# Packing a two-part stationary operand into one matmul, and a mean by two fp32r matmuls in place of one fp32

### What does this kernel compute?

```python
proj = h @ w_in[l]
q_a, f_a, i_a, g_a, q_b, k_b, v_b, f_b = jnp.split(proj, split_points, axis=-1)   # f_b: (1, 256, 8)
...
logf = jax.nn.log_sigmoid(f_logit.astype(jnp.float32) + gate_bias.astype(jnp.float32))
...
# hgrn2_mixer, o: (1, 8 heads, 256, 128)
o = gla_chunkwise(qh, kh, vh, jnp.log(f))
o = o * lax.rsqrt(jnp.mean(o * o, axis=-1, keepdims=True) + EPS) * norm_gain.astype(jnp.float32)
```

### What was edited?

The low part of the forget weights moves into columns 64 to 111 of the same 128-column operand whose columns 0 to 47 hold the high part. One matmul per k tile then gives all products: rows 0 to 47 of the result are the high part's, rows 64 to 111 the low part's. ScalarE copies the latter's product with the high part of the activations to partitions 0 to 47 (`fe`), and VectorE adds it in. For the mean, `meanw` is copied to an fp32r matrix once, ScalarE and VectorE split each head's squares into two fp32r parts, and two fp32r matmuls sum them.

```diff
+        meanr = sb("meanr", [P, P], F32R)
...
+        SQ_HI, SQ_LO = at("square_hi", 192, [P, SLOT], F32R), at("square_lo", 152, [P, SLOT], F32R)
...
-        fwhi = at("fwhi", 176, [P, KT, P], F32R)
-        fwlo = at("fwlo", 184, [P, KT, P], F32R)
+        fw = at("fw", 176, [P, KT, P], F32R)
+        fwhi, fwlo = fw[:, :, 0:6 * HH], fw[:, :, 64:64 + 6 * HH]
...
-            pool.memset(fwhi[:, :, :].bitcast(F32), 0.0).then_inc(fw_zero, 1)
-            pool.memset(fwlo[:, :, :].bitcast(F32), 0.0).then_inc(fw_zero, 1)
+            pool.memset(fw[:, :, :].bitcast(F32), 0.0).then_inc(fw_zero, 1)
...
             for k in range(KT):
-                pe.matmul(TB[:, :], fwhi[:, k, :], ahl[:, k, :, :], start=k == 0, stop=False)
-                last = pe.matmul(TB[:, 0:TOK], fwlo[:, k, :], ah[:, k, :], start=False, stop=k == KT - 1)
+                last = pe.matmul(TB[:, :], fw[:, k, :], ahl[:, k, :, :], start=k == 0, stop=k == KT - 1)
...
-                        pe.wait_ge(r_sq, 2 * (b + 1))
-                        pe.matmul(XP[b], meanw[:, :], KE[:, b * 512:(b + 1) * 512], start=True, stop=True)\
-                            .then_inc(r_stat, 1)
+                        w = slice(b * 512, (b + 1) * 512)
+                        pe.wait_ge(r_sql, 2 * (b + 1))
+                        pe.matmul(XP[b], meanr[:, :], SQ_HI[:, w], start=True, stop=False)
+                        pe.matmul(XP[b], meanr[:, :], SQ_LO[:, w], start=False, stop=True).then_inc(r_stat, 1)
...
             split(act, True, 0)
+            act.activation(meanr[:, :], meanw[:, :], ACT.Copy)
             split(act, True, 1)
...
+                if m == 0:
+                    act.wait_ge(fg_done, 1)
+                    act.activation(fe, TB[64:64 + FR, 0:TOK], ACT.Copy).then_inc(fg_rest, 1)
...
                     act.activation(head(KE, h), head(OUT, h), ACT.Square).then_inc(r_sq, 1)
+                    act.wait_ge(r_sq, h + 1)
+                    act.activation(head(SQ_HI, h), head(KE, h), ACT.Copy).then_inc(r_sqh, 1)
...
-                    dve.wait_ge(fg_done, 1)
                     dve.wait_ge(fb_loaded, 96)
+                    dve.wait_ge(fg_rest, 1)
                     dve.tensor_scalar(fx, TB[0:FR, 0:TOK], fbias[0:FR, 0:1], None, ALU.add).then_inc(fg_bias, 1)
                     dve.wait_ge(fg_bias, 1)
-                    dve.tensor_tensor(fx, fx, TB[0:FR, TOK:2 * TOK], ALU.add).then_inc(fg_seq, 1)
+                    dve.tensor_tensor(fx, fx, TB[0:FR, TOK:2 * TOK], ALU.add).then_inc(fg_bias, 1)
+                    dve.wait_ge(fg_bias, 2)
+                    dve.tensor_tensor(fx, fx, fe, ALU.add).then_inc(fg_seq, 1)
...
+                h = step - 2
+                if 0 <= h < HH:
+                    dve.wait_ge(r_sqh, h + 1)
+                    dve.tensor_tensor(head(SQ_LO, h), head(KE, h), head(SQ_HI, h).bitcast(F32), ALU.subtract).then_inc(r_sql, 1)
```

More of the change, by code:

```diff
@@ L190, in program @@
         fw_loaded, fb_loaded, fw_hi, fw_lo = sem("fw_loaded"), sem("fb_loaded"), sem("fw_hi"), sem("fw_lo")
-        fg_done, fg_seq, fg_act, fw_zero = sem("fg_done"), sem("fg_seq"), sem("fg_act"), sem("fw_zero")
+        fg_done, fg_rest, fg_seq, fg_act, fw_zero = sem("fg_done"), sem("fg_rest"), sem("fg_seq"), sem("fg_act"), sem("fw_zero")
         sel_seq, gate_seq, fg_bias = sem("sel_seq"), sem("gate_seq"), sem("fg_bias")
@@ L196, in program @@
                                                        sem("r_kv"), sem("r_state"), sem("r_o"), sem("r_oev"))
+        r_sqh, r_sql = sem("r_square_hi"), sem("r_square_lo")
         r_sq, r_stat, r_ln, r_rstd, r_seq, r_hi, r_lo = (sem("r_sq"), sem("r_stat"), sem("r_ln"), sem("r_rstd"),
@@ L1132, in _ @@
             act.wait_ge(fw_loaded, 16)
-            act.wait_ge(fw_zero, 2)
+            act.wait_ge(fw_zero, 1)
             for j in range(6):
```

### What does the profiler show before the change?

How to read it: one execution, slowest core, us unless ns; L and a number is a source line. 1 busy time by engine, 2 the same in 40 slices (tenths; PEclk the granted TensorE clock), 3 DMA queues, 4 the chain that set the end, 5 groups by cost and what they waited for, 6 DMA issues and landing times.

```text
span 2032.0 us, 24665 instructions
## 1 busy us (share of the span) xinstructions
PE 2001.1 (98%) x10731; PEld 1718.2 (85%) x10731; DVE 1239.0 (61%) x1105; ACT 866.2 (43%) x806; POOL 21.8 (1%) x62
## 2 busy tenths in 40 slices
PE   7999999999999999999999999999999999999998
PEld 6888988888888888888888888888878888888886
DVE  6665556655666664456666545657865864566665
ACT  5444344445544443334444435343434433344542
POOL 2000000000000000000000000000000000000000
PEclk9999999999999999999999999999999999999999
DMA  9756455475565655565555666745485655554552
GB/s 340 233 167 186 125 167 165 153 264 193 189 206 174 199 185 189 187 198 194 187 186 194 250 209 202 233 150 183 154 328 186 218 186 189 185 157 150 195 199 88
DMA packets 295000, 393.22 MB, mean 194 GB/s; under 512 B 6414, under 2 KB 225355, under 8 KB 293227
## 3 DMA queue, kind: packets, MB, share of 16 engines
q1 hardware_dynamic: 292032, 365.19, 55.4%
q0 software_dynamic: 2400, 26.28, 3.3%
q10 hardware_dynamic: 459, 0.16, 0.0%
HBM read 383.22 MB, written 8.39 MB: 193 GB/s over the span
## 4 chain that ended last, share of the span: by engine, by line
PE 94%; DVE 3%; ACT 1%; issue 1%; DMA 1%; SPq 0%; DVEq 0%; ACTq 0%
PE G L383 37%; PE G L387 18%; PE G L428 11%; PE G L430 11%; PE G L429 11%; PE SB L687 1%; DVE hl_ring L353 1%; ACT hl_ring L350 1%; PE OB L708 1%; DMA xt<-in_x 1%; DVE ytmp L634 0%; PE G L450 0%; PE G L449 0%; PE G L448 0%; DVE ringscr L1655 0%
## 5 line engine op out<-in xcount | busy, mean ns | idle before, releaser
L353 DVE TENSOR_TENSOR hl_ring<-raw,hl_ring 128x2048 fp32r<-128x2048 f32 (+1 forms) x348 | 784.0, 2256 | 522.5 <-ACT hl_ring L350 522.0
L350 ACT ACTIVATE hl_ring<-raw 128x2048 fp32r<-128x2048 f32 (+1 forms) x348 | 655.1, 1886 | 589.4 <-PE G L430 309.4
L383 PE MATMUL G<-ahl,hl_ring 128*128 128x512 f32 x2112 | 666.0, 397 | 0.0
L387 PEld LDWEIGHTS G<-ahl,hl_ring 128*128 128x128 f32 x2112 | 397.3, 188 | 93.0
L387 PE MATMUL G<-ahl,hl_ring 128*128 128x256 f32 x2112 | 415.3, 278 | 0.0
L383 PE MATMUL G<-ops,hl_ring 128*128 128x512 f32 x1216 | 384.7, 398 | 1.3 <-DVE hl_ring L353 1.3
L383 PEld LDWEIGHTS G<-ahl,hl_ring 128*128 128x128 f32 x2112 | 321.9, 189 | 0.8 <-issue 0.5
L387 PEld LDWEIGHTS G<-ops,hl_ring 128*128 128x128 f32 x1216 | 228.7, 188 | 53.5
L387 PE MATMUL G<-ops,hl_ring 128*128 128x256 f32 x1216 | 239.3, 278 | 0.0
L383 PEld LDWEIGHTS G<-ops,hl_ring 128*128 128x128 f32 x1216 | 185.6, 189 | 1.8 <-DVE hl_ring L353 1.5
L428 PE MATMUL G<-hl_ring,hhl 128*128 128x512 f32 x352 | 137.1, 390 | 0.0
(11 more groups left out here) (335 smaller groups left out, 1726.5 us busy)
## 6 DMA issues: line engine op xcount, KB each, us to landing
raw<-in_w_in SPq DMA_DIRECT2D x120, 1024.0 KB, 5.4
raw<-in_w_out SPq DMA_DIRECT2D x48, 1024.0 KB, 5.2
raw<-in_w_ffn_gate SPq DMA_DIRECT2D x44, 1024.0 KB, 5.1
raw<-in_w_ffn_up SPq DMA_DIRECT2D x44, 1024.0 KB, 5.1
raw<-in_w_ffn_down SPq DMA_DIRECT2D x40, 1024.0 KB, 5.2
raw<-in_w_kv_shared SPq DMA_DIRECT2D x24, 1024.0 KB, 5.2
raw<-in_w_mem_kv SPq DMA_DIRECT2D x16, 1024.0 KB, 5.1
ahl<-memop_scratch POOLq DMA_DIRECT2D x2, 4096.0 KB, 15.0
```

The source lines that it names most:

```text
L350: eng.activation(hi[:, s, 0:size], raw[:, r, 0:size], ACT.Copy).then_inc(hi_ready, 1)
L353: eng.tensor_tensor(lo[:, s, 0:size], raw[:, r, 0:size], hi[:, s, 0:size].bitcast(F32), ALU.subtract).then_inc(lo_ready, 1)
L383: eng.matmul(G[:, 2 * pair + b, :], hi[:, s, w], p.rhs(k), start=first and q == 0, stop=False)
L387: last = eng.matmul(G[:, 2 * pair + b, 0:TOK], lo[:, s, w], p.rhs(k)[:, 0, :], start=False, stop=final and q == len(ks) - 1)
```

### How long did it take before?

| | |
|---|---|
| time, median of 3 | 2033.76 us (2032.54 to 2034.07) |
| the profiled execution: time, span | 2033.74 us, 2032.0 us |
| granted TensorE clock | 0.997 of full speed |
| busy, share of the span: TensorE, VectorE, ScalarE, GpSimd | 98%, 61%, 43%, 1% |
| chain that ended last | TensorE 94%, VectorE 3%, ScalarE 1%, issue 1%, DMA 1% |
| TensorE busy in 137.2 to 142.9 us (forget logits) | 5.70 of 5.70 us |
| TensorE busy in 143.0 to 187.0 us (`in_i`) | 44.00 of 44.00 us |
| TensorE busy in 237.3 to 239.8 us (one step of the recurrence) | 2.50 of 2.50 us |
| TensorE busy in 273.1 to 276.6 us (mean of the squares) | 3.50 of 3.50 us |

### What was predicted before the run?

TensorE, busy for 98% of the span, was taken to bound the kernel. Savings of 1.92 us (forget logits) and 1.58 us (mean), together 3.50 us, with added work hidden, gave 2030.3 us, range 2028.8 to 2032.3 us.

### Did it help?

Run time stayed within half a per cent, down by 0.18%.

The changed kernel took 2030.39 us (median of 14 runs, 2028.65 to 2032.26), the kernel before 2033.90 us (14 runs, 2032.54 to 2034.93). The ratio is 0.9982, with a 95% interval of 0.9974 to 0.9989: 3.5 us or 0.18% faster, which is clear of zero and just inside the 0.2% bound. The profiled execution took 2030.76 us, with a span of 2029.0 us; the one before had 2032.0 us.

The account below looks back on a forecast made before the run.

Parts of the forecast that it names:

- The forget logits: Forget block on TensorE: 32 matmuls taking 5.65 us become 16 fp32r matmuls taking 3.73 us, 1.92 us saved.
- The mean: Mean on TensorE: four fp32 matmuls, 3.44 us, become eight fp32r matmuls, 1.86 us, 1.58 us saved.
- The added work: ScalarE's copy and VectorE's subtraction delay the next weights' split 0.4 to 0.8 us a step, within 10 us of slack.
- Passing on to the end: Stages after the edits: bound by TensorE too, so nothing should take the 3.50 us gain back.
- The strongest way to a slower kernel: Recurrence: copy and subtraction on TensorE's path add 6.7 us, giving 2037 us; slower by over 0.2% had chance 0.04.
- a gain of more than 0.2%: Whole kernel: needs 4.07 us saved, somewhat more than the sum of both edits; chance 0.25.

### Why was the prediction right?

The forecast was 2030.3 us, with a range of 2028.8 to 2032.3 us; the changed kernel took 2030.39 us, against 2033.90 us before.

**The main cause.** TensorE's own stream sets the time here, and the change takes 3.57 us out of it: 1.99 us in the forget logits and 1.58 us in the mean. With both blocks repeated eight times, the kernel before and the changed one were 29.4 us apart, against 8 x 3.57 = 28.6 us from the trace of the single blocks. That the medians give 3.51 us, almost exactly the 3.50 us of the forecast, is in part luck: their interval is 2.2 to 5.3 us. What bears the forecast out is the length of the two blocks in the traces.

**The forget logits.** The forecast was that the block goes from 5.65 to 3.73 us, by counting 16 matmuls of 512 columns at 0.233 us, the spacing of the weight tiles behind the block. It took 3.66 us, 0.229 us each: 1.99 us saved instead of 1.92. The spacing of the neighbours was a good price to take, 2% too high. The Trainium skill's page "TensorE: Matmul & The Clock Gate", section "Back-to-back issue gap", gives about 216 ns for an isolated matmul of 512 columns at 2.4 GHz, and about 131 ns as the sustained spacing of pairs of weight load and matmul. The block's 229 ns stand 6% over the first figure. The second is not seen here: at a granted clock of 1.00, 128 such pairs in a row took 29.04 us, 227 ns each, so here the measurement decides.

**The mean.** The forecast was that four fp32 matmuls, 3.44 us, become eight fp32r matmuls of 1.86 us. They took exactly that. A whole fp32 matmul of 512 columns costs 0.86 us, in two records of 0.43 us, and an fp32r one 0.23 us, so two of them still win.

**The added work.** The forecast was that the copy and the subtraction of the squares, 0.42 us each a head, vanish in 10 us of slack between the split of a weight tile and TensorE's use of it. In the changed kernel 9.8 us of the 10.2 us are left. With this work put fourfold into the kernel before and TensorE left alone, the time was 2033.66 us against 2033.89 us. The steps of the recurrence stayed 8.04 us apart. The strongest way to a slower kernel, 6.7 us of this work on TensorE's path, isn't there.

**Passing on to the end.** The forecast was that later stages keep the gain. From the end of the mean to the end of the span the two traces took 1755.38 and 1755.41 us.

**What the forecast left out.** Two things move the time by a good part of the gain. The first is the start. The trace of the changed kernel reaches the forget block 0.60 us late, so the profiled pair shows 3.0 us of gain and not 3.57. The kernel before with its blocks repeated, unchanged up to that point, was late by 0.56 us as well: this is scatter of the first loads, not part of the change. The second is TensorE's clock at one place near 1478 us, after a wait of 2.78 us for VectorE. In the traces of the kernel before and of the changed kernel it falls there to 0.50 of full speed; in the traces with only the mean changed and with the fourfold added work it stays at 1.00 behind the same wait, and the rest of the kernel is 1.2 us shorter (552.3 against 553.5 us). The forecast gave a gain of more than 0.2% a chance of 0.25; the medians came out at 0.18%, with an interval of 0.11 to 0.26%, so on which side of 0.2% the change lies stays open.

**What stays unresolved.** Either part alone was faster by more than its trace accounts for: 2.5 us instead of 2.0 with the forget operand alone (2031.38 us) and 1.9 instead of 1.6 us with the mean alone (2031.97 us). Their sum, 4.4 us, isn't the 3.5 us of both. The intervals of these medians are 2 us to either side, which is wider than the gap, and the traces show the blocks at 3.65 and 1.86 us as they should be, so no interaction is shown. In the one trace with only the mean changed, the clock near 1478 us explains 1.2 us beyond the mean itself. How often the clock falls there in the executions behind the medians isn't known, as each kernel has one trace.

### What carries over to other kernels?

Where one engine's stream is the time, the price of a small edit is its length in that stream, by the spacing of starts (not the length of records) of like instructions next to it; then look at whether the work moved to other engines still ends before that engine comes for what they make. When the effect is as small as the scatter of the medians, compare the two traces stretch by stretch, or repeat the edited block several times in both kernels. Look in such a comparison for a stretch where the granted clock differs, and leave it out of the account.

An unused half of a stationary operand is a place for a second operand whose moving side is the same: the extra rows cost no time on TensorE (0.229 us a matmul here, against 0.233 us for the weight tiles behind it), only an eviction and an addition elsewhere.

### What did the runs show of the hardware that was not expected?

- The repeated fp32r mean matmuls alternate between two moving operands and load the same weights each time; they start 0.23 us apart, as the weight tiles do. The fp32 ones stay at 0.429 us a record over 64 records in a row, so that is their steady price and not one of a short block.
- Two programs that are the same up to the forget block reached it 0.56 us apart (137.36 and 137.92 us). For a gain of 3.5 us, a single pair of profiles is off by a sixth from this alone.
- After one and the same wait of 2.8 us on TensorE at 1478 us of 2032 us in the kernel before, the granted clock fell to 0.50 in five of the seven traces and stayed at 1.00 in the other two (with only the mean changed, and with the added work fourfold). Matmuls of 512 columns then start 0.43 us apart instead of 0.23 us, and the fall costs 1.2 us in all.
